# Eight sample queries copied to all partitions by transfers inside SBUF instead of selecting matrix products

## The chip, the cores and the metric

The kernel runs on one core of one Trainium2 chip. The time is that of the device for one execution, in microseconds (us); each time that stands for a kernel is the median of several runs. Besides, one execution was recorded by the hardware profiler, and all views and rows below are of that one.

## The reference

The reference is one inference step of a small decoder with two groups of tokens: a prompt of 512 rows and eight samples of one new token each. The first layer mixes by a gated convolution and by attention, the second by pooling, and each is followed by an expert retrieval (8 heads, 16 experts of 16,384 for each row). What the change touches is the attention of the eight samples. Each has its own cache of 1,024 key rows with 8 heads of 64; of them the last 128, and every fourth and sixteenth of the older ones, are read.

```python
def dilated_branch_sample(q, k_all, v_all, window, dil, wb):
    T = q.shape[1]
    n_back = window // dil
    idx = wb + jnp.arange(T)[:, None] - jnp.arange(n_back + 1)[None, :] * dil
    ...
    kg = k_all[:, idx]
    vg = v_all[:, idx]
    s = jnp.einsum('bthd,btjhd->bhtj', q, kg)
    ...
    o = jnp.einsum('bhtj,btjhd->bthd', p, vg) / den.transpose(0, 2, 1)[..., None]
```

So sample b's query, 512 numbers, is multiplied with 256 of its own key rows, and summed for each head.

## The kernel before

Rows lie on the 128 partitions. The prompt's four tiles of 128 rows are handled in two halves; the samples go with the first half. The kernel has an opening and a long stage of gathers. The **opening** does the first half: norm, projections, attention, output projection, the second norm, the queries and scores of the expert retrieval, and the first search. Then, for each tile and head, **the gathers** fetch 16 expert rows for every prompt row by an index that the search found, VectorE multiplies them with the row, ScalarE makes a gate of the product, and TensorE adds the gated rows up in PSUM. All other work (the second half, the second layer) is laid between the gathers by a table of time slots, the agenda. The opening is not in that table: its pieces are run in the order of a list (`whole_pieces`), and each engine goes through the list and does its part of a piece, so each engine's order is fixed, and engines wait for each other by semaphores.

In the opening the **attention loop** has 17 steps m. A step has a piece "attend" (TensorE: scores of head m+1, transposes of the probabilities of m, weighting of m-1; VectorE: mask and maximum of m+1), the exponentials on ScalarE, one chunk of a projection for the convolution (TensorE, 16 products, line 987; c chunks in steps 0 to 3, x chunks in 4 to 7, b chunks in 8 to 11), "count" (VectorE multiplies the probabilities of m+1), and in steps 0 to 7 a piece for sample m, here called "qrep".

A sample's query must meet keys that lie on all 128 partitions. The eight queries, copied by ScalarE into the rows `q_s` (partitions 0 to 7, 512 numbers each), are spread so: TensorE multiplies `q_s` with a selector `sel` that has ones in row b alone (`sample_query`, line 1056); this puts query b on all 128 partitions of a PSUM bank. VectorE then multiplies two key rows on each partition (one transfer of keys holds 256) with the bank (`sample_scored`, line 1773) and sums by head (line 1776), which counts up `k_scored`. PSUM has five banks that rotate over all such jobs (`psum_jobs`); a job waits till the job five before it has been emptied.

The keys of sample n come by three transfers (`load_kv`, lines 769 to 771), into four places in turn. Those of samples 4 to 7 go to the places of 0 to 3, and so wait on `k_scored`. All loads and stores of that time but the copies of the caches are issued by the sync engine, in order and on one queue: weight chunks of 1 MB in pairs (line 746), keys and values, stores (lines 727, 798). The copies from old caches to new ones (2 MB each) are issued by GpSimd on the other queue, when TensorE has reached certain pieces. After step 7, all eight sums done, TensorE transposes the samples' scores (line 1064).

Of the kernel before, what the change touches and what calls it, by code (L numbers as in the profile page):

```python
# [30 lines left out]
P = 128  # L31
# [4 lines left out]
B = 8  # L36
# [3 lines left out]
DA = NH * HD  # L40
# [59 lines left out]
def whole_pieces(l, b):  # L100
# [23 lines left out]
    if (l, b) == (0, 0):  # L124
# [17 lines left out]
        for m in range(BT * NH + 1):  # L142
            out.append((("attend", b, m), 0.9))
            out.append((("exp", b, m + 1), 0.9))
            if m == 8:
                out.append((("scored_sample",), 1))
                out.append((("tails", b), 1))
            if m < 12:
                out.append((gated[m], 2.8))
            if m == NH:  # L150
                out.append((("yT", b, 0), 0.3))
            out.append((("count", b, m + 1), 0.9))
            if m < 8:
                out.append((("qrep", m), 1))
            elif m == 8:
                out.append((("weighed",), 0))
            else:
                if m == 9:
                    out.append((("weights",), 1))
                for n in OUTPUTS_AT.get(m, ()):  # L160
                    out.append((("so", n), 1))
                if m == BT * NH - 1:
                    out.append((("masked",), 1))
                if m == BT * NH:
                    out.append((("gathered",), 1))
# [181 lines left out]
def jobs_of(piece):  # L347

    kind = piece[0]
    if kind in ("hT", "qa", "sa", "yT", "p", "v", "kn", "vn", "vs", "wo", "wt", "pp", "pps", "pl", "q", "sc"):  # L350
        return [piece]
    if kind == "small":
        return [("conv_state",), ("conv_w",)]
    if kind == "own":
        return [("kns",), ("qns",)]
    if kind == "tails":
        return [("us",)] if piece[1] == 0 else [("utail",)]
    if kind == "attend":
        b, m = piece[1:]
        out = []  # L360
        if m + 1 < BT * NH:
            out.append(("s", b, m + 1))
        if 0 <= m < BT * NH:
            out.append(("pT", b, m))
        if m == BT * NH:
            out.append(("yT", b, BT - 1))
        return out
    if kind == "qrep":
        return [piece]
    if kind in ("rep", "gain", "prow"):  # L370
        return [(kind, piece[1], half) for half in range(2)]
    if kind == "scored_sample":
        return [("ssT",)]
    if kind == "weights":
        return [("spT",)]
    return []
# [42 lines left out]
def build(nc, x_prompt, x_sample, state_conv, state_win_k, state_win_v, state_pool, norm_mix, w_in_ab,  # L419
# [5 lines left out]
    with ctx:  # L425
# [3 lines left out]
        def sem(name):  # L429
            return ctx.enter_context(nc.semaphore(name))  # L430
# [78 lines left out]
        def kv_rows(n):  # L509
# [16 lines left out]
        q_s, k_s, v_s, unew, v_own = (RING[:, o + n * DA:o + (n + 1) * DA] for n in range(5))  # L526
        qk_own = v_own
        o += 5 * DA
        sel = RING[:, o:o + B * P].rearrange("p (b n) -> p b n", b=B)
        o += B * P  # L530
        conv_rows = RING[0:3 * CA, o:o + P]
        conv_st_rows = RING[0:2 * B, o + P:o + P + DA]
        o += P + DA
# [33 lines left out]
        pT = [SC[:, b * BT * HC * NK:b * BT * HC * NK + BT * D].rearrange("p (t c n) -> p t c n", t=BT, c=KD)  # L567
              for b in range(2)]
        prev_rows = YTf[:, 2 * HT_N + 4 * NK:2 * HT_N + 4 * NK + D]
        poolw = KT[:, :, :].rearrange("p c n -> p (c n)").rearrange("p (g k n) -> p g k n", g=NG, k=2)  # L570
        pscale = VN[:, 0:2, :].rearrange("p a n -> p (a n)")
        pbias = VN[:, 2:4, :].rearrange("p a n -> p (a n)")
# [46 lines left out]
        row_rooted = sem("row_rooted")  # L619
        first_picked = sem("first_picked")  # L620
        rows_normed = sem("rows_normed")
        sel_ready = sem("sel_ready")
        own_scored = sem("own_scored")
        own_weighed = sem("own_weighed")
        max_ready = sem("max_ready")
# [28 lines left out]
        def bank(name):  # L654
            return PSUM[:, JOBS[name][0], :]

        def wait_full(eng, name):
            b, use = JOBS[name]
            eng.wait_ge(bank_full[b], use + 1)

        def emptied(ins, name):
            ins.then_inc(bank_emptied[JOBS[name][0]], 1)

        def wait_emptied(eng, name):
            b, use = JOBS[name]
            eng.wait_ge(bank_emptied[b], use + 1)
# [56 lines left out]
        def _(sp):  # L723
            stores = [0]
            def store(out, src):
                stores[0] += 16
                sp.dma_start(out, src).then_inc(stored, 16)
# [45 lines left out]
            def front(piece):  # L773
# [27 lines left out]
                if piece[0:3] == ("p", 0, "k") and piece[3] % 2 == 1:  # L801
                    load_kv(2 + piece[3] // 2)
                if piece == ("own",):
                    store(conv_sample[0, :, 0, :], state_conv[0, :, 1, :])
                    store(pool_sample[0, :, 0:PS - 1, :], state_pool[0, :, 1:PS, :])
                if piece == ("scored_sample",):
                    sp.dma_start(SKT[:, :, :], peer_subkeys[0]).then_inc(sk_loaded, 16)
                if kind == "qrep":
                    load_kv(piece[1] + NKV)
                    if piece[1] in (5, 7):  # L810
                        load_kv(3 * NKV + piece[1] // 2 - 2)
# [138 lines left out]
        def _(pe):  # L950
            opened = []

            def open_bank(name):
                b, use = JOBS[name]
                assert use == sum(JOBS[other][0] == b for other in opened), name
                opened.append(name)
                if use:
                    pe.wait_ge(bank_emptied[b], use)
                return PSUM[:, b, :]

            def close_bank(ins, name):
                ins.then_inc(bank_full[JOBS[name][0]], 1)
# [84 lines left out]
                    last = nc.tensor.matmul(out, masked[:, c * P:(c + 1) * P], by_sample, start=False, stop=True)  # L1047
                last.then_inc(sy_done, 1)

            def sample_query(b):  # L1050

                if b == 0:
                    wait_emptied(pe, ("qns",))
                    pe.wait_ge(sel_ready, 1)
                out = open_bank(("qrep", b))
                close_bank(nc.tensor.matmul(out[:, :], sel[0:B, b, :], q_s[0:B, :], start=True, stop=True), ("qrep", b))

            def sample_scores():

                pe.wait_ge(k_scored, B)  # L1060
# [101 lines left out]
            def front(piece):  # L1162
# [59 lines left out]
                    attend(b, m)  # L1222
                if kind == "yT":
                    turned(*piece[1:])
                if kind == "qrep":
                    sample_query(piece[1])
                if kind == "scored_sample":
                    sample_scores()
                if kind == "weights":
# [305 lines left out]
        def _(dve):  # L1535
# [89 lines left out]
                row_squares(t + 1)  # L1625
            row_by_row(0)
            dve.wait_ge(pool_consts, 2)
            V.tensor_copy(sel[0:B, :, :], ident[0:B, 0:B].unsqueeze(2).to_broadcast([B, B, P])).then_inc(sel_ready, 1)
            step(V.tensor_reduce(sel_b[:], ident[:].rearrange("p (h b) -> p b h", b=B),
                                 AX.X, ALU.add))  # L1630
            step(V.tensor_reduce(by_sample, ident[0:B * NH, 0:B * NH].rearrange("p (b h) -> p b h", b=B),
# [135 lines left out]
            def sample_scored(b):  # L1767

                dve.wait_ge(kv_loaded[b % NKV], 48 * (b // NKV + 1))
                wait_full(dve, ("qrep", b))  # L1770
                if b:
                    dve.wait_ge(k_scored, b)
                emptied(V.tensor_tensor(prod.rearrange("p (t n) -> p t n", t=2), kv[:, b % NKV, :, :],
                                        bank(("qrep", b)).unsqueeze(1).to_broadcast([P, 2, DA]), ALU.mult), ("qrep", b))
                wait_emptied(dve, ("qrep", b))
                V.tensor_reduce(S_all[:, :, b, :], prod.rearrange("p (t h d) -> p t h d", t=2, h=NH), AX.X,
                                ALU.add).then_inc(k_scored, 1)

# [104 lines left out]
            def front(piece):  # L1883
# [26 lines left out]
                    attend(*piece[1:])  # L1910
                if kind == "count" and piece[2] < BT * NH:
                    counted(*piece[1:])
                if kind == "qrep":
                    sample_scored(piece[1])
                if kind == "scored_sample":
                    sample_maximum()
# [276 lines left out]
```

## Time and profile before

| | |
|---|---|
| median of three runs | 2985.74 us (2985.22 to 2985.9) |
| the profiled execution | 2987.37 us |
| its span, first to last instruction | 2985.4 us |
| TensorE busy | 2590.8 us, 87% |
| VectorE busy | 2076.5 us, 70% |
| ScalarE busy | 1281.4 us, 43% |
| DMA, moved over the span | 1213.29 MB, 406 GB/s |
| mean granted TensorE clock | 0.972 |

The span runs from the first to the last instruction; the execution's own time has some 2 us around it. Busy times are sums over instructions that partly lie beside each other, so they say which engine has much to do, not which one ends last. For that there is the chain of waits: it starts from the last instruction and goes back, at each step to what released it. A row of it has a start, a length and what ran. Lines (L1056) are those of the kernel before. The names in a row are the buffers written and read; RING, SC and H are large areas of SBUF that hold many things in turn (in the opening RING holds keys, queries and the second weight pairs, SC the half's queries and scores).

### The profile page before, as it was taken

The numbers are of one execution on the slowest core, as the hardware profiler recorded it, in microseconds if no ns is written. First come the engines' busy times: TensorE is split into PE (matmuls) and PEld (weight loads), VectorE is DVE, ScalarE is ACT, GpSimd is POOL, SyncE is SP. The second block draws the span as 40 slices with busy tenths as digits, with TensorE's granted clock in tenths as the row PEclk, the third lists the DMA queues.
The fourth block names the chain that finished last, engine by engine and source line by source line (L and its number), as shares of the span: only waits on it lengthen the run. The fifth ranks groups of instructions, "written<-read, shape, count | busy, mean of one in ns | idle before, by whom it ended". The sixth has DMA issues, their size and how long they took to land.

```text
span 2985.4 us, 26394 instructions
## 1 busy us (share of the span) xinstructions
PE 2590.8 (87%) x7285; PEld 1273.1 (43%) x7285; DVE 2076.5 (70%) x4938; ACT 1281.4 (43%) x3753; POOL 1220.2 (41%) x1104
## 2 busy tenths in 40 slices
PE   8999998999988888888888888888999978777787
PEld 6675564555544443334444334333444422222222
DVE  2657766887767667776667677777666766677666
ACT  2113445555434435444444444445443444444444
POOL 2013543444444434444444444445334444444442
PEclk9999999999999999999999999999999999999999
DMA  9979999999999999999999999999999999999997
GB/s 354 353 276 388 396 421 415 422 398 406 421 421 421 421 421 394 421 420 421 422 421 421 411 409 410 421 421 419 417 421 420 409 422 411 421 417 418 407 415 330
DMA packets 174565, 1213.29 MB, mean 406 GB/s; under 512 B 19685, under 2 KB 20721, under 8 KB 32843
## 3 DMA queue, kind: packets, MB, share of 16 engines
q0 software_dynamic: 155904, 1124.11, 91.5%
q1 hardware_dynamic: 18515, 87.51, 7.5%
q8 instruction: 58, 0.95, 0.1%
q14 instruction: 88, 0.72, 0.1%
HBM read 1206.90 MB, written 38.37 MB: 417 GB/s over the span
## 4 chain that ended last, share of the span: by engine, by line
DMA 45%; PE 36%; DVE 8%; ACT 6%; issue 3%; POOL 1%; ACTq 0%; POOLq 0%; DVEq 0%
DMA RING<-in_peer_uv,idx 44%; PE PSUM L1308 22%; PE PSUM L987 10%; DVE RING L2039 4%; ACT diag L1509 2%; ACT L1500 1%; PE PSUM L998 1%; ACT gate L1505 1%; DMA RING<-in_peer_uv,pidx 1%; POOL RING L935 1%; PE PSUM L969 1%; ACT act_h L1500 1%; ACT L1488 1%; PE PSUM L1296 1%; PE PSUM L1086 0%
## 5 line engine op out<-in xcount | busy, mean ns | idle before, releaser
L1308 PE MATMUL PSUM<-RING,diag 128*128 128x512 f32 (+1 forms) x4032 | 1957.3, 622 | 359.6 <-ACT diag L1509 353.3
L935 POOL DMA_INDIRECT RING<-in_peer_uv,idx x1024 | 1168.5, 1141 | 1550.3 <-PE PSUM L1308 1426.8
L2039 DVE CUSTOM_DVE_ANT_0 RING<-RING,H 128x1024 f32<-128x1024 f32 x1032 | 1262.3, 1224 | 703.3 <-DMA RING<-in_peer_uv,idx 697.5
L1308 PEld LDWEIGHTS PSUM<-RING,diag 128*128 128x128 f32 (+1 forms) x4032 | 731.5, 193 | 1425.7 <-ACT diag L1509 788.7
L1500 ACT ACTIVATE act_h<-dots 128x1 f32<-128x1 f32 x1040 | 208.1, 200 | 1108.7 <-DVE dots L2039 1107.1
L1509 ACT ACTIVATE diag<-ident,gate 128x128 f32<-128x128 f32 x992 | 398.3, 402 | 33.1 <-PE PSUM L1308 0.6
L987 PE MATMUL PSUM<-HT,WCH 128*128 128x256 f32 (+2 forms) x1408 | 334.0, 384 | 1.4 <-ACT HT L1361 1.3
L1505 ACT ACTIVATE gate<-act_h,ex 128x1 f32<-128x1 f32 x992 | 292.1, 294 | 32.3
L987 PEld LDWEIGHTS PSUM<-HT,WCH 128*128 128x128 f32 x1408 | 265.1, 192 | 93.6 <-issue 61.7
L1500 ACT ACT_TABLE_LOAD x90 | 115.5, 1283 | 5.6 <-DVE dots L2039 4.0
L1361 ACT ACTIVATE YT<-PSUM 128x256 f32<-128x256 f32 (+4 forms) x70 | 27.3, 390 | 173.9 <-PE PSUM L987 157.4
L2039 DVE DVE_READ_ACCUMULATOR2_ANT dots<- 128x1 f32 x1040 | 85.3, 82 | 0.0
L1488 ACT ACT_TABLE_LOAD x66 | 84.7, 1283 | 1.2
L1380 ACT ACTIVATE H<-H,negm 128x128 f32<-128x128 f32 (+3 forms) x32 | 18.0, 562 | 98.7 <-DVE negm L1741 98.6
L1296 PEld LDWEIGHTS PSUM<-SKT,YT 128*128 128x128 f32 (+1 forms) x316 | 41.4, 172 | 34.2 <-issue 29.9
L969 PE MATMUL PSUM<-ident,H 128*128 128x128 f32 (+1 forms) x200 | 33.9, 290 | 18.0 <-POOL POOL_STATE_M L884 9.7
L1296 PE MATMUL PSUM<-SKT,YT 128*128 128x128 f32 (+1 forms) x316 | 49.2, 278 | 0.0
L924 POOL DMA_DIRECT2D out_win_v_sample<-in_state_win_v x16 | 9.8, 617 | 92.9 <-PE PSUM L987 59.9
L987 PE MATMUL PSUM<-HT,RING 128*128 128x264 f32 x192 | 46.9, 402 | 0.0
L2017 DVE TENSOR_TENSOR onehot<-cij,iota 128x512 f32<-128x512 uint32 x65 | 44.6, 687 | 0.0
L2020 DVE TENSOR_TENSOR onehot<-onehot,si 128x512 f32<-128x512 f32 x65 | 44.6, 685 | 0.0
L2022 DVE TENSOR_REDUCE picked<-onehot 128x32 f32<-128x512 f32 x65 | 44.2, 680 | 0.0
(265 smaller groups left out, 1535.4 us busy)
## 6 DMA issues: line engine op xcount, KB each, us to landing
WCH<-in_peer_wq SPq DMA_DIRECT2D x28, 1024.0 KB, 9.1
WCH<-in_w_in_ab SPq DMA_DIRECT2D x18, 1024.0 KB, 9.6
RING<-in_peer_uv,idx POOLq DMA_INDIRECT x1024, 15.0
out_win_k_sample<-in_state_win_k POOLq DMA_DIRECT2D x8, 2016.0 KB, 12.0
out_win_v_sample<-in_state_win_v POOLq DMA_DIRECT2D x8, 2016.0 KB, 11.0
RING<-in_w_in_ab SPq DMA_DIRECT2D x6, 1024.0 KB, 11.8
WCH<-in_w_out_ab SPq DMA_DIRECT2D x6, 1024.0 KB, 9.6
X<-in_x_prompt SPq DMA_DIRECT2D x4, 512.0 KB, 4.4
```

The costliest lines, as they stand in the source:

```text
L935: pool.indirect_dma_start(rows[:, use % SLOTS, :], None, peer_uv.rearrange("l e n -> (l e) n"), bass.IndirectOffsetOnAxis(ap=at, axis=0),) ...
L969: last = nc.tensor.transpose(out[0:cols, n * width:n * width + rows], src, ident[0:rows, 0:rows])
L987: last = nc.tensor.matmul(out[:, lo:width], w[k], rows[:, k, lo:width], start=(k == 0), stop=(k == KD - 1))
L1296: last = nc.tensor.matmul(out[0:m, j * P:(j + 1) * P], qp[:, hc % 2, j * P:j * P + m], SKT[:, hc, :], start=True, stop=True)
L1308: last = nc.tensor.matmul(PSUM[0:out_n, accumulator(n) + half, :], diag[:, at % DIAGS, 0:out_n], rows[:, use % SLOTS, D + half * 512:D + h ...
L1488: nc.scalar.activation(ex[:, par, :], cs[:, par, :], ACT.Exp, bias=ncs[:, par:par + 1], accum_out=exsum[:, par:par + 1]).then_inc(gates_ex ...
L1500: chain(nc.scalar.activation(act_h[:, st, column], dots[:, st, column], ACT.Gelu))
L1505: chain(nc.scalar.activation(gate[:, st, column], act_h[:, st, column], ACT.Copy, scale=weight))
L1509: nc.scalar.activation(diag[:, at % DIAGS, 0:n], selector, ACT.Copy, scale=gate[:, st, column]).then_inc(diag_ready, 1)
L2017: left(V.tensor_tensor(onehot[:], cij[:].unsqueeze(3).to_broadcast([P, 2, TOP, TOP]), iota16[:].unsqueeze(1).unsqueeze(1).to_broadcast([P, ...
L2020: left(V.tensor_tensor(onehot[:], onehot[:], si[:].unsqueeze(2).to_broadcast([P, 2, TOP, TOP]), ALU.mult))
L2039: V.tensor_tensor_reduce(out=u, in0=u, in1=row, scale=1.0, scalar=0.0, op0=ALU.mult, op1=ALU.add, accum_out=dots[:, tau % SETS, k:k + 1]). ...
```

## The change

The selecting products go, and with them the selector `sel`, its semaphore, and the eight jobs of the PSUM rotation. In the piece "own" the sync engine now waits till ScalarE has copied the queries, and issues eight transfers. Transfer b reads row b of `q_s` 128 times and writes it to all partitions of `q_rows[:, b, :]`, a free part of SC. It counts up a semaphore of its own, and sample b's product on VectorE waits for that and reads the query from there. The piece "qrep" is now called "step" and holds only VectorE's part and the loads of keys.

```diff
             if m < 8:
-                out.append((("qrep", m), 1))
+                out.append((("step", m), 0.1))
...
+        q_rows = SC[:, 0:B * DA].rearrange("p (b n) -> p b n", b=B)
...
                 if piece == ("own",):
+                    wait_emptied(sp, ("qns",))
+                    for b in range(B):
+                        sp.dma_start(q_rows[:, b, :], q_s[b:b + 1, :].unsqueeze(1).to_broadcast([1, P, DA])).then_inc(q_spread[b], 16)
                     store(conv_sample[0, :, 0, :], state_conv[0, :, 1, :])
                     store(pool_sample[0, :, 0:PS - 1, :], state_pool[0, :, 1:PS, :])
...
-                out = open_bank(("qrep", b))
-                close_bank(nc.tensor.matmul(out[:, :], sel[0:B, b, :], q_s[0:B, :], start=True, stop=True), ("qrep", b))
...
-            V.tensor_copy(sel[0:B, :, :], ident[0:B, 0:B].unsqueeze(2).to_broadcast([B, B, P])).then_inc(sel_ready, 1)
...
                 dve.wait_ge(kv_loaded[b % NKV], 48 * (b // NKV + 1))
-                wait_full(dve, ("qrep", b))
+                dve.wait_ge(q_spread[b], 16)
                 if b:
                     dve.wait_ge(k_scored, b)
-                emptied(V.tensor_tensor(prod.rearrange("p (t n) -> p t n", t=2), kv[:, b % NKV, :, :],
-                                        bank(("qrep", b)).unsqueeze(1).to_broadcast([P, 2, DA]), ALU.mult), ("qrep", b))
-                wait_emptied(dve, ("qrep", b))
+                step(V.tensor_tensor(prod.rearrange("p (t n) -> p t n", t=2), kv[:, b % NKV, :, :],
+                                     q_rows[:, b, :].unsqueeze(1).to_broadcast([P, 2, DA]), ALU.mult))
```

On the sync engine, between the last pair of weights that it loads ahead of the attention loop (WCH<-in_w_in_ab) and the keys of sample 4 (RING<-in_state_win_k, the first three rows that wait on `k_scored`), the order before is:

```order
L746 DMA WCH<-in_w_in_ab 128x2048 [waits bank_full3]
L798 DMA out_win_k_prompt<-SC 128x512 [waits bank_emptied4]
L798 DMA out_win_k_prompt<-SC 128x512 [waits bank_emptied0]
L727 DMA out_conv_sample<-in_state_conv 8x512
L727 DMA out_pool_sample<-in_state_pool 8x14336
L727 DMA out_win_v_prompt<-VN 128x512 [waits bank_emptied3]
L727 DMA out_win_v_prompt<-VN 128x512 [waits bank_emptied4]
L769 DMA RING<-in_state_win_k 128x512 [waits k_scored]
```

And now, at the same place (the eight new transfers are the rows SC<-RING):

```order
L743 DMA WCH<-in_w_in_ab 128x2048 [waits bank_full3]
L795 DMA out_win_k_prompt<-SC 128x512 [waits bank_emptied4]
L795 DMA out_win_k_prompt<-SC 128x512 [waits bank_emptied0]
L803 DMA SC<-RING 128x1x512 [waits bank_emptied2]
L803 DMA SC<-RING 128x1x512 x7
L724 DMA out_conv_sample<-in_state_conv 8x512
L724 DMA out_pool_sample<-in_state_pool 8x14336
L724 DMA out_win_v_prompt<-VN 128x512 [waits bank_emptied3]
L724 DMA out_win_v_prompt<-VN 128x512 [waits bank_emptied4]
L766 DMA RING<-in_state_win_k 128x512 [waits k_scored]
```

The eight transfers stand behind the key stores, and ahead of four other stores and of the keys of sample 4.

On TensorE, steps 0 and 1 of the attention loop (L987 the chunk, L1008 the scores, L969 and L1019 transposes and weighting) are before:

```order
L987 MATMUL PSUM<-HT,RING 128x264 x8
L1056 MATMUL PSUM<-RING 128x512
L1008 MATMUL PSUM<-KT,SC 128x128
L969 MATMUL PSUM<-ident,H 128x128
L1019 MATMUL PSUM<-VN,H 128x64
L987 MATMUL PSUM<-HT,RING 128x264 x8
L1056 MATMUL PSUM<-RING 128x512
```

And now:

```order
L987 MATMUL PSUM<-HT,RING 128x264 x8
L1008 MATMUL PSUM<-KT,SC 128x128
L969 MATMUL PSUM<-ident,H 128x128
L1019 MATMUL PSUM<-VN,H 128x64
L987 MATMUL PSUM<-HT,RING 128x264 x8
L1008 MATMUL PSUM<-KT,SC 128x128
```

The scores of the next head follow the chunk at once. (In the trace a product of this type appears as two instructions.) VectorE's order is as before, less the copy that made the selector; its product now waits on `q_spread0` to `q_spread7` in place of the banks.

## Rows read from the trace of the kernel before

**Rows 1.** The page: span, queue of the gathers, chain by line

```profile
span 2985.4 us, 26394 instructions
...
q0 software_dynamic: 155904, 1124.11, 91.5%
...
DMA RING<-in_peer_uv,idx 44%; PE PSUM L1308 22%; PE PSUM L987 10%; DVE RING L2039 4%; ACT diag L1509 2%; ACT L1500 1%; PE PSUM L998 1%; ACT gate L1505 1%; DMA RING<-in_peer_uv,pidx 1%; POOL RING L935 1%; PE PSUM L969 1%; ACT act_h L1500 1%; ACT L1488 1%; PE PSUM L1296 1%; PE PSUM L1086 0%
```

**Rows 2.** Chain of waits, 60 to 80 us: start, length, what

```profile
61.75 0.93 ACT RING L1361 x2
...
66.69 5.06 PE PSUM L987 x16
71.74 1.05 PE PSUM L1056 x2
...
78.72 0.26 PE PSUM L969
```

**Rows 3.** Chain of waits, 88 to 100 us

```profile
95.26 0.26 PE PSUM L969
...
95.69 3.62 PE PSUM L987 x16
99.30 1.05 PE PSUM L1056 x2
```

**Rows 4.** Chain of waits, 104 to 123 us

```profile
110.54 0.60 PE PSUM L1056
...
111.47 0.01 DVE den L1748
...
111.68 1.23 DVE RING L1773
...
112.94 1.23 DVE SC L1776
...
114.21 0.64 PE PSUM L1064 x2
```

**Rows 5.** Timeline of SP, 60 to 65 us: start, time to issue, what

```profile
60.22 0.35 SPq L746 DMA_DIRECT2D WCH<-in_w_in_ab  x1
61.28 0.90 SPq L798 DMA_DIRECT2D out_win_k_prompt<-SC  x2
```

**Rows 6.** DMA issues at 60.2 and 61.3 us: KB, us to landing

```profile
WCH<-in_w_in_ab SPq DMA_DIRECT2D x1, 1024.0 KB, 14.3
...
out_win_k_prompt<-SC SPq DMA_DIRECT2D x1, 256.0 KB, 14.2
```

**Rows 7.** DMA queue: packets, MB, share of 16 engines; 2975:2977, then 2983:2985.4

```profile
q1 hardware_dynamic: 144, 0.52, 64.5%
...
out_y_prompt<-H SPq DMA_DIRECT2D x1, 512.0 KB
...
q1 hardware_dynamic: 16, 0.03, 9.7%
...
out_y_sample<-H SPq DMA_DIRECT2D x1, 32.0 KB
```

**Rows 8.** Timeline of VectorE, 99 to 101 us

```profile
99.41 0.42 DVE L1698 TENSOR_TENSOR SC<-PSUM,SC 128x256 f32<-128x256 f32 x1 [1.28 <-PE PSUM L987]
...
100.03 0.08 DVE L1748 DVE_READ_ACCUMULATOR2_ANT den<- 128x1 f32 x1
```

**Rows 9.** Timeline of VectorE, 60 to 80 us

```profile
72.90 1.22 DVE L1773 TENSOR_TENSOR RING<-RING,PSUM 128x1024 f32<-128x1024 f32 x1 [5.26 <-PE PSUM L1056]
...
76.77 0.08 DVE L1748 DVE_READ_ACCUMULATOR2_ANT den<- 128x1 f32 x1
```

**Rows 10.** The page's groups: VectorE's product with two SBUF inputs

```profile
L2039 DVE CUSTOM_DVE_ANT_0 RING<-RING,H 128x1024 f32<-128x1024 f32 x1032 | 1262.3, 1224 | 703.3 <-DMA RING<-in_peer_uv,idx 697.5
```

**Rows 11.** Stretches: busy time by engine, granted clock, DMA share, GB/s

```profile
64.00:66.00 2.00, 0.38 (x4) 0.18 (x4) 1.22 (x6) 1.79 (x3) 0.00 (x0) 1.00 1.03 434
66.00:70.00 4.00, 3.79 (x10) 3.03 (x11) 1.10 (x7) 0.40 (x1) 0.00 (x0) 0.57 1.00 419
```

More of the change, by code:

```diff
@@ L367, in jobs_of @@
         return out
-    if kind == "qrep":
-        return [piece]
     if kind in ("rep", "gain", "prow"):
@@ L528, in build @@
         o += 5 * DA
-        sel = RING[:, o:o + B * P].rearrange("p (b n) -> p b n", b=B)
-        o += B * P
         conv_rows = RING[0:3 * CA, o:o + P]
@@ L621, in build @@
         rows_normed = sem("rows_normed")
-        sel_ready = sem("sel_ready")
+        q_spread = [sem(f"q_spread{n}") for n in range(B)]
         own_scored = sem("own_scored")
@@ L807, in front @@
                     sp.dma_start(SKT[:, :, :], peer_subkeys[0]).then_inc(sk_loaded, 16)
-                if kind == "qrep":
+                if kind == "step":
                     load_kv(piece[1] + NKV)
@@ L1048, in gather_heads @@
                 last.then_inc(sy_done, 1)
[L1050 to L1054, printed above, removed]
-                out = open_bank(("qrep", b))
-                close_bank(nc.tensor.matmul(out[:, :], sel[0:B, b, :], q_s[0:B, :], start=True, stop=True), ("qrep", b))
             def sample_scores():
@@ L1224, in front @@
                     turned(*piece[1:])
-                if kind == "qrep":
-                    sample_query(piece[1])
                 if kind == "scored_sample":
@@ L1912, in front @@
                     counted(*piece[1:])
-                if kind == "qrep":
+                if kind == "step":
                     sample_scored(piece[1])
```

## Prediction

> **What bounds the kernel now.** I read the page first. Its chain of waits gives 44% of the span to the gathers of expert rows, and the gathers' queue holds the DMA engines 91.5% of the time [rows 1]. The gather stage starts only when the opening (attention of the first half, then the first search, to about 231 us) is done, and nothing in it can start sooner than its first index. So a microsecond gained or lost in the opening moves the end by a microsecond, unless the opening hides it.
>
> Second, the chain of waits in the opening, 60 to 120 us. It lies on TensorE nearly throughout: each step of the attention loop carries one weight chunk (3.62 us, line 987) and one pair of L1056 of 1.05 us, the selecting product [rows 2, 3]. The reader should see that L1056 is on the chain at each of the eight steps. At the last step the chain leaves TensorE for VectorE (product L1773, sum L1776) and comes back at 114.21 [rows 4].
>
> Third, the DMA queues, since the change moves the work there. The sync engine issues the last chunk load of that time at 60.22 and the two key stores from 61.28 [rows 5]; they land 14.3 and 14.2 us later [rows 6], so a transfer issued behind them finds a full queue until about 75. Fourth, the only transfer of the trace that reads a few neighbouring partitions of SBUF and nothing else beside it: the store of the samples' output at the very end [rows 7].
>
> **The change part by part.** *Removed: eight selecting products.* Seven take 1.05 us of the chain and the eighth 0.60 of it [rows 2, 3, 4], together 7.95 us. Not all comes back. In steps 4 to 7 VectorE takes up a projection chunk (L1698) before it can multiply the probabilities that TensorE transposes next: the chunk ends at 99.30, L1748's accumulator is read by 100.11 [rows 3, 8], so 0.81 us pass in which TensorE now has only the 0.42 us of the next scores. The least period there is 0.81 + 0.43 (transposes and weighting, 95.26 to 95.69) + 3.62 = 4.86 us against 5.51 (71.74 to 99.30 are five steps), so 0.65 a step, not 1.05. In step 7 the path goes over VectorE anyway: its product could start when the accumulator is read at 111.48 instead of 111.68, which gives 0.2 [rows 4]. The most that the removal can give is 4 x 1.05 + 3 x 0.65 + 0.2 = 6.35 us.
>
> *Removed: the selector's copy (one VectorE instruction at 12 us).* Nothing waits for it. *Removed: eight uses of the rotating PSUM banks.* Every job still follows the fifth one before it, except three transposes much later, where the job before is long empty. Nothing either way. The weight of 0.1 instead of 1 changes no time slot, since these pieces are in the opening, which is run in order without the agenda.
>
> *Changed: the product reads the query from SBUF instead of PSUM.* 1.22 us now [rows 9]; the 128x1024 product with two SBUF inputs (L2039) takes 1.224 [rows 10]. Nothing.
>
> *Added: eight transfers, each of 128 rows of 2 KB, all 128 read from one row of one partition.* They are issued once ScalarE has copied the queries, at 62.68 [rows 2], behind the stores above, and sample b's product now waits for transfer b. No row shows such a transfer, so bounds. Low: 256 KB over all sixteen engines at the gathers' rate. That queue moved 1124.11 MB in 91.5% of sixteen engines' span [rows 1], 25.7 GB/s an engine, 412 GB/s in all: 0.64 us each. High: one partition feeds its sixteen readers no faster than one engine can move, 262,144 B / 25.7 GB/s = 10.2 us each. The nearest row decides between them. The last store reads 4 KB from each of partitions 0 to 7 with eight engines: 16 packets (eight are completions of a few ns) took 9.7% of sixteen engines in the 2.4 us to the end of the span, 3.8 us, so 0.47 us a packet of 4 KB; the same packets from 128 partitions took 64.5% of 16 x 2 us, 20.6 us for 128, 0.16 each [rows 7]. So eight engines on eight neighbouring partitions slowed each other by 2.9. Four sharing one outlet of one engine's rate would take up to 0.64 us each, eight sharing one 1.28; 0.47 fits two outlets of four, started one after the other. Its destination is HBM, but so is that of the quick ones. Sixteen engines on one partition are the extreme of this, so I take 10.2 us.
>
> The Trainium skill (SBUF — State Buffer, "Door 1: The DMA port swizzle") says that a transfer's rate depends on how many of sixteen ports its partitions reach, puts partitions 0 to 3 on one and 4 to 7 on another, and measured 27.6 GB/s for partitions 0 to 3. By that figure a transfer would take 9.5 us and the forecast below would be some 6 us lower; the trace agrees so far as eight packets can show it.
>
> *The sum.* The first transfer starts when the stores ahead have gone, about 75. Eight at 10.2 us, one after the other, since the queue is served in order: the last lands at 156.6. Samples 0 to 3 find their keys loaded; the products pace with the transfers (10.2 us against the 2.4 they need). But the keys of sample 4 are loaded into the place of sample 0 after its sums, at 75 + 10.2 + 2.4 = 88, in the same queue, behind all eight transfers and 976 KB of stores. Those and the 512 KB of keys go at 412 GB/s, 3.7 us: they land at 160.3. That wait takes the place of the removed products, and behind it on VectorE stand the next scores and probabilities, so TensorE stops two steps later. From there steps 4 to 7 run at 4.86: 160.3 + 3 x 4.86 + 2.44 (product and sum) = 177.3. TensorE has stood still then; after 64 to 66, where it worked 0.38 us of 2, the clock fell to its lower level, 1.2 of 2.4 GHz, for most of the next 4 us (0.57 granted) [rows 11], and that chunk took 5.06 instead of 3.62 [rows 2, 3]. I add one such 1.44: 178.8 against 114.17, when the last sum ends now [rows 4]. So +64.6 us. What follows is the same work in the same order, and at that point no cover is left: the weights of the later chunks stand in the queue before or beside the keys and are needed later. The profiled execution took 2987.37 us around its span of 2985.4; its own time becomes 3052. It lies 1.63 above the median of the three runs, 2985.74, and the same step on the median gives 3050, the predicted time.
>
> **Rivals.** *Full rate: no change.* Each transfer takes 0.64 us. Then the first lands at about 76.2, 0.7 behind the key stores (61.28 + 14.2 = 75.5) [rows 5, 6]. Its product starts 3.3 us later than the 72.90 of now, and the probabilities that TensorE transposes in step 2 come at 76.85 + 3.3 = 80.15 [rows 9], where TensorE without its first two products would want them at 78.72 - 2.1 = 76.62 [rows 2]. It ends up 1.4 late there, and gains 2 x 1.05 + 3 x 0.65 + 0.2 = 4.25 afterwards: 2.8 faster, 2983, inside 0.2% (6 us, about what a measurement of this kernel can tell from no change). For it: 128 rows can be shared out over all sixteen engines, and the loads in rows 6 queue without a slow packet being needed to explain them. Against: rows 7. It decides below some 2.1 us a transfer, where the 64.6 of the sum is used up (8.1 us less for each of eight). The Trainium skill (SBUF — State Buffer, "Summary: rules for kernel authors") gives 436 GB/s as the rate for SBUF to SBUF; by that rule each would take 0.6 us and this rival would be the result. No run here shows it yet. A gain over 0.2% needs, beside the full rate, the first transfer past the queue by 72, and even then has 6.35 us at most.
>
> *In between.* The outlet serves several readers at once, 2 to 7 us a transfer. Each us less than 10.2 takes 8 us from the sum: 5 us gives 64.6 - 41.6 = +23, 3009; at 2.5 us it is +3, 2989. For it: the shared packets in rows 7 were slowed by 2.9 and not by the full four.
>
> *Worse.* The slow packets also hold the engines against the cache copies on the other queue, or a partition gives sixteen readers half an engine's rate: 15 to 20 us a transfer, +100 to +145, 3090 to 3130. For it: rows 6, where store and load already queue for 14 us. Against: the copies use other places and finish before the stop.
>
> **Chances.** One outlet (3020 to 3075): 0.70. Full rate: 0.15, of which 0.02 over 0.2% faster. In between: 0.09, of which 0.02 within 0.2%. Worse: 0.06. So slower 0.83, same 0.15, faster 0.02. The range holds the first case, nearly all that lies between and the lower part of the worst: 3000 to 3095, leaving out some 0.20. The forecast's own range is 3020 to 3075 (6.4 to 13.3 us a transfer, the rest as above).
>
> **What would show it.** The product of sample 0 should wait for its transfer till about 85 us, the next three follow at 10 us; the DMA row should show few GB/s moved while the engines are busy from 75 to 157; sample 4's product should wait for its keys to about 160, and TensorE should idle some 30 us before. The gather stage should be as long as before. Steps of 0.6 us between the landings, or keys of sample 4 landing before 100, would prove the forecast wrong.

## The result and the profile after

The change makes the kernel slower: 3045.65 us (median of 6 runs, 3042.15 to 3048.03) against 2985.8 us (6 runs beside them, 2985.22 to 2987.28), a ratio of 1.020, interval 1.019 to 1.021. The forecast was 3050 with a range of 3000 to 3095. Its end was right to 4 us; one of its steps was not.

The page of the changed kernel, the lines that answer to [rows 1]: span, and the two DMA queues (packets, MB, share of sixteen engines).

```profile
span 3044.7 us, 26368 instructions
...
q0 software_dynamic: 155904, 1124.11, 89.7%
q1 hardware_dynamic: 19667, 89.61, 9.1%
```

The gathers move the same bytes in the same packets; the span is 59.3 us longer, and all of it lies before them: VectorE multiplies the first gathered row at 293.29 us instead of 232.25. Where it lies is seen in the chain of waits of the changed kernel, 60 to 180 us (start, length, what), which answers to [rows 2 to 4]:

```profile
61.78 0.94 ACT RING L1351 x2
...
62.74 0.60 SPq L803
...
71.00 15.62 SPq L803
...
86.66 15.28 SPq L724
...
102.00 14.39 SPq L724
...
116.43 11.79 SPq L724
...
128.27 7.47 SPq L724
...
135.79 3.30 SPq L766
...
140.45 14.94 DMA RING<-in_state_win_k
...
155.41 1.24 DVE RING L1762
...
160.21 6.08 PE PSUM L987 x16
...
174.66 0.41 PE PSUM L1056 x2
```

Up to 61.78 the two chains agree to 0.03 us. Then TensorE, on the chain nearly throughout before, is gone from it for 97 us. In its place stands SPq, the sync engine's sequencer, which takes up to 15.6 us to issue one transfer (L803 the eighth of the new ones, L724 the stores behind them, L766 the first keys of sample 4). Last comes the transfer of those keys, then the four products that are left. TensorE starts the transposes of the samples' scores (L1056 here, L1064 before) at 174.66 instead of 114.21 [rows 4]: 60.45 us later, of which 59.3 arrive at the end of the span.

VectorE's timeline of the changed kernel, its products of queries and keys (start, length, what; in brackets the idle time before it and what ended it):

```profile
82.96 1.22 DVE L1762 TENSOR_TENSOR RING<-RING,SC 128x1024 f32<-128x1024 f32 x1 [15.29 <-DMA SC<-RING]
...
92.58 1.23 DVE L1762 TENSOR_TENSOR RING<-RING,SC 128x1024 f32<-128x1024 f32 x1 [5.67 <-issue]
...
102.19 1.23 DVE L1762 TENSOR_TENSOR RING<-RING,SC 128x1024 f32<-128x1024 f32 x1 [5.66 <-issue]
...
109.40 1.22 DVE L1762 TENSOR_TENSOR RING<-RING,SC 128x1024 f32<-128x1024 f32 x1 [3.25 <-issue]
...
155.41 1.23 DVE L1762 TENSOR_TENSOR RING<-RING,SC 128x1024 f32<-128x1024 f32 x1 [42.06 <-DMA RING<-in_state_win_k]
...
172.13 1.22 DVE L1762 TENSOR_TENSOR RING<-RING,SC 128x1024 f32<-128x1024 f32 x1
```

Two waits show. The products of samples 0 to 3 follow their transfers, 9.6, 9.6 and 7.2 us apart, where before they were 5.5 apart. Then sample 4's product waits 42.06 us for keys. The product itself takes 1.22 us, as from PSUM [rows 9].

The DMA issues of the changed kernel, of 62.7 to 62.8 us and of 76 to 96 us (packets, MB, share of sixteen engines by queue; then for each kind of issue KB and us from issue to landing):

```profile
SC<-RING SPq DMA_DIRECT2D x1, 256.0 KB, 20.1
...
DMA packets 296, 0.54 MB, mean 27 GB/s; under 512 B 32, under 2 KB 32, under 8 KB 296
...
q1 hardware_dynamic: 296, 0.54, 89.6%
...
out_win_k_sample<-in_state_win_k POOLq DMA_DIRECT2D x1, 2016.0 KB, 62.6
SC<-RING SPq DMA_DIRECT2D x1, 256.0 KB, 71.4
```

The sixteen engines are busy 89.6% of the time and move 27 GB/s. The 32 smallest packets are completions, so the other 264 take 16 x 20 x 0.896 / 264 = 1.09 us each for 2 KB. The first transfer lands at 62.74 + 20.1 = 82.8, the eighth at 71.00 + 71.4 = 142.4; the same rows of the other six give 92.5, 102.1, 109.4, 119.1, 128.9 and 138.5. A copy of a cache on GpSimd's queue, issued in that time (at 76.8), needs 62.6 us (11.1 before, the median of three); nothing waits for it on the chain. All 296 packets of the stretch are the sync engine's: the copy moved none before 98 us.

### The profile page after: what moved, and what is told of

The parts are those of the page before. It is cut to its first block, busy times and chain, and to the rows that moved or that the text cites. A ratio compares the mean times of both kernels' runs of the same rounds, so it can differ in the third digit from the quotient of the medians.

```text
span 3044.7 us, 26368 instructions
## 1 busy us (share of the span) xinstructions
PE 2593.9 (85%) x7269; PEld 1282.0 (42%) x7269; DVE 2076.5 (68%) x4937; ACT 1280.0 (42%) x3753; POOL 1231.6 (40%) x1104
## 4 chain that ended last, share of the span: by engine, by line
DMA 44%; PE 35%; DVE 7%; ACT 6%; issue 3%; SPq 3%; POOL 1%; DVEq 0%; POOLq 0%; ACTq 0%
DMA RING<-in_peer_uv,idx 43%; PE PSUM L1298 22%; PE PSUM L987 9%; DVE RING L2027 4%; SPq L724 2%; ACT diag L1499 2%; ACT L1490 1%; PE PSUM L998 1%; ACT gate L1495 1%; DMA RING<-in_peer_uv,pidx 1%; POOL RING L935 1%; PE PSUM L969 1%; SPq L803 1%; ACT act_h L1490 1%; ACT L1478 1%
## 5 line engine op out<-in xcount | busy, mean ns | idle before, releaser
L935 POOL DMA_INDIRECT RING<-in_peer_uv,idx x1024 | 1182.9, 1155 | 1533.9 <-PE PSUM L1298 1411.2
L987 PE MATMUL PSUM<-HT,WCH 128*128 128x256 f32 (+2 forms) x1408 | 337.8, 387 | 1.6 <-ACT HT L1351 1.4
L987 PEld LDWEIGHTS PSUM<-HT,WCH 128*128 128x128 f32 x1408 | 267.8, 194 | 95.5 <-issue 62.3
L969 PE MATMUL PSUM<-ident,H 128*128 128x128 f32 (+1 forms) x200 | 34.9, 296 | 76.5 <-DVE den L1737 62.6
L969 PEld LDWEIGHTS PSUM<-ident,H 128*128 128x128 f32 (+1 forms) x200 | 24.3, 154 | 104.8 <-DVE den L1737 70.6
L1762 DVE TENSOR_TENSOR RING<-RING,SC 128x1024 f32<-128x1024 f32 x8 | 9.8, 1225 | 75.4 <-DMA RING<-in_state_win_k 45.6
L924 POOL DMA_DIRECT2D out_win_k_sample<-in_state_win_k x16 | 10.0, 631 | 123.1 <-PE PSUM L987 80.1
L987 PE MATMUL PSUM<-HT,RING 128*128 128x264 f32 x192 | 51.8, 432 | 0.0
```

The lines of the kernel that those rows point to most:

```text
L935: pool.indirect_dma_start(rows[:, use % SLOTS, :], None, peer_uv.rearrange("l e n -> (l e) n"), bass.IndirectOffsetOnAxis(ap=at, axis=0),) ...
L969: last = nc.tensor.transpose(out[0:cols, n * width:n * width + rows], src, ident[0:rows, 0:rows])
L987: last = nc.tensor.matmul(out[:, lo:width], w[k], rows[:, k, lo:width], start=(k == 0), stop=(k == KD - 1))
```

## Experiments

The theories at the start. *One outlet*: a transfer that reads one partition 128 times is slow by its source. *Inside SBUF*: any transfer from SBUF to SBUF is. *One address*: reading one row 128 times is. And for the keys of sample 4: they are late by their *place* in the sync engine's queue, or because the slow packets hold the *engines* against every queue. Seven runs are single executions beside one of the kernel before on the same chip (2985.14 for the first four, 2987.1 for the two queues and the unread transfers); only large differences are read from them.

**The source spread over 128 partitions.** Each transfer reads 128 partitions of the prompt's rows (the samples' scores are then of other numbers).

```diff
-  sp.dma_start(q_rows[:, b, :], q_s[b:b + 1, :].unsqueeze(1).to_broadcast([1, P, DA])).then_inc(q_spread[b], 16)
+  sp.dma_start(q_rows[:, b, :], X[:, 1, 0:DA]).then_inc(q_spread[b], 16)
```

> The same eight transfers, same bytes, same rows written, same place on the sync engine's queue; but each reads 2 KB from each of the 128 partitions (the prompt's first tile) instead of one partition's row 128 times. The samples' attention so works on the prompt's rows and not on the queries. Theory 'one outlet' (what one partition gives to all its readers limits a transfer): 0.6 to 1.3 us a transfer, the first lands near 76 us, the last before 85, sample 4's keys in time; total 2983 to 2992 us. Rival 'inside SBUF' (a transfer that reads and writes SBUF is this slow from anywhere): 9 to 10 us each, total about 3045.

Measured: 2986.67 us. Its DMA engines from 74 to 84 us, then its chain of waits:

```profile
DMA packets 1253, 4.03 MB, mean 403 GB/s; under 512 B 125, under 2 KB 129, under 8 KB 1237
```

```profile
60.35 15.11 DMA SC<-X
...
75.55 1.24 DVE RING L1762
...
79.56 0.47 PE PSUM L969
...
80.42 5.86 PE PSUM L987 x16
...
114.14 0.41 PE PSUM L1056 x2
```

The eight land from 75.5 to 83.4 us, 1.1 apart, while the other queue moves its own data beside them; at the 403 GB/s of all queues together a transfer of 256 KB would be 0.65 us. So the source decides, and "inside SBUF" falls. This is the prediction's rival of the full rate, with its condition fulfilled, and it gains nothing: the first transfer waits for the full queue until 75.5, TensorE stands still till 79.56 and its next chunk takes 5.86 us instead of 3.62. The Trainium skill (SBUF — State Buffer, "Summary: rules for kernel authors") gives 436 GB/s for SBUF to SBUF. This trace has 403 with sources on 128 partitions, other transfers among it, and the changed kernel's has 27 with one.

**The source one row of HBM.** Each transfer reads one row of the samples' input 128 times (scores of other numbers again).

```diff
-  sp.dma_start(q_rows[:, b, :], q_s[b:b + 1, :].unsqueeze(1).to_broadcast([1, P, DA])).then_inc(q_spread[b], 16)
+  sp.dma_start(q_rows[:, b, :], x_sample[b, :, 0:DA].to_broadcast([P, DA])).then_inc(q_spread[b], 16)
```

> The same eight transfers, but each reads one 2 KB row of HBM (half of the sample's input row) 128 times; the samples' attention works on that and not on the queries. Theory 'one outlet' (the limit is the SBUF partition's): an HBM row read 128 times is quick, 0.6 to 1.5 us each, total 2983 to 2992 us. Rival 'one address' (sixteen engines at one row are slow wherever it lies): 9 us each or more, total about 3045 or above.

Measured: 2996.49 us. All eight landed from 78.5 to 90.3, so "one address" falls too; what is left is the one partition. The time over the kernel before comes from elsewhere. In part it is a later key load, as its chain of waits shows: the keys of sample 7 took 20.5 us.

```profile
94.50 20.54 DMA RING<-in_state_win_k
...
115.07 1.24 DVE RING L1762
```

That does not make all of the 11 us: the transposes start 3.4 us later than before (117.60) and the first gathered row is multiplied 4.9 later (237.14). The rest lies in the gathers: from there to the end of the span it is 2757.6 us here, and 2749.7 to 2753.2 in the other traces. Whether the transfers have to do with that, one execution does not tell.

**The transfers on GpSimd's queue.** The same transfers, issued by GpSimd ahead of its sixth cache copy; the sync engine's queue is free of them.

```diff
-  wait_emptied(sp, ("qns",))
-  for b in range(B):
-      sp.dma_start(q_rows[:, b, :], q_s[b:b + 1, :].unsqueeze(1).to_broadcast([1, P, DA])).then_inc(q_spread[b], 16)
...
+  wait_emptied(pool, ("qns",))
+  for s in range(0, 8):
+      pool.dma_start(q_rows[:, s, :], q_s[s:s + 1, :].unsqueeze(1).to_broadcast([1, P, DA])).then_inc(q_spread[s], 16)
```

> The eight transfers as changed, but issued by GpSimd on its own queue, between the fifth and the sixth copy of a cache, so that the sync engine's queue (key loads, weights, stores) has none of them. Theory 'outlet and queue': a transfer still takes 9.6 us, the last lands near 140, and the key loads of samples 4 to 7 arrive ahead of them, so the last sum ends at about 145 to 150 instead of 174.6: total 3014 to 3024 us. Rival 'queue alone' (the loss is only that keys stand behind the transfers): total below 2995. Rival 'rate alone' (the place in the queue does not matter): total about 3045.

Measured: 3044.02 us. Its timeline of the sync engine (start, time to issue, what) and the issues from 60 to 150 us:

```profile
86.34 0.34 SPq L766 DMA_DIRECT2D RING<-in_state_win_k  x1
86.73 13.45 SPq L767 DMA_DIRECT2D RING<-in_state_win_k  x1
100.22 8.91 SPq L768 DMA_DIRECT2D RING<-in_state_win_k  x1
```

```profile
SC<-RING POOLq DMA_DIRECT2D x8, 256.0 KB, 50.8
```

The three loads of sample 4's keys are now issued from 86.3 on, with no slow transfer ahead of them on their queue. Yet the second and third take the sync engine 13.45 and 8.91 us to issue, and sample 4's product starts only at 146.94. The place in the queue is not what costs. That was my own step, and it falls: the sums of all samples end only 4.0 us sooner than in the changed kernel.

**Transfers for samples 0 to 3 alone.** Samples 4 to 7 keep their selecting products.

```diff
-  for b in range(B):
+  for b in range(4):
...
+  return [("qrep", piece[1])] if piece[1] >= 4 else []
```

> Transfers for samples 0 to 3 only; samples 4 to 7 have the selecting products of before. The theory's sum with four transfers in place of eight: last of the four lands near 110, the sync engine gets through its stores earlier, sample 4's keys land near 120, then steps at 5.5 us: last sum near 140, +26, total 3006 to 3018 us. If the loss were a fixed price of having such transfers in the queue at all: about 3045. If only the first transfer's wait counted: below 2995.

Measured: 3014.82 us, inside the range. VectorE's timeline, products of samples 3 and 4:

```profile
107.41 1.23 DVE L1782 TENSOR_TENSOR RING<-RING,SC 128x1024 f32<-128x1024 f32 x1 [1.29 <-issue]
...
121.86 1.22 DVE L1782 TENSOR_TENSOR RING<-RING,PSUM 128x1024 f32<-128x1024 f32 x1 [7.95 <-DMA RING<-in_state_win_k]
```

The cost goes with the number of transfers: 29.7 us for four, 59.9 for eight. The keys of sample 4 land 14 us after the last transfer, as in the changed kernel (13.0).

**Transfers that no product reads.** The kernel before, with its selecting products, and the eight transfers added; VectorE waits for them after the eight sums.

```diff
+  wait_emptied(sp, ("qns",))
+  for b in range(B):
+      sp.dma_start(q_rows[:, b, :], q_s[b:b + 1, :].unsqueeze(1).to_broadcast([1, P, DA])).then_inc(q_spread[b], 16)
...
+  for n in range(B):
+      dve.wait_ge(q_spread[n], 16)
```

> The kernel before, selecting products and all, to which the eight transfers are added at the same place; no product reads them, only the samples' maximum, after the eight sums, waits until all have landed. If the slow packets hold the DMA engines (theory after the run on GpSimd's queue), the keys of sample 4 land at about 150 to 156 although no product waits for a transfer, and the time is 3040 to 3050, as with the change. If what costs is that the products wait for their transfers, the keys of sample 4 land below 100, only the maximum waits (to about 143, after the sums at 114), and the time is at most 29 us over the kernel before, 3005 to 3016.

Measured: 3045.02 us, the time of the changed kernel. Its timeline of VectorE, products of samples 3 and 4, and its DMA engines from 78 to 96 us:

```profile
87.03 1.22 DVE L1778 TENSOR_TENSOR RING<-RING,PSUM 128x1024 f32<-128x1024 f32 x1 [1.56 <-issue]
...
151.16 1.22 DVE L1778 TENSOR_TENSOR RING<-RING,PSUM 128x1024 f32<-128x1024 f32 x1 [58.96 <-DMA RING<-in_state_win_k]
```

```profile
DMA packets 267, 0.49 MB, mean 27 GB/s; under 512 B 28, under 2 KB 28, under 8 KB 267
```

This settles the mechanism. The first four products run at the old pace, none waits for a transfer, and the fifth waits 59 us for keys. The waits that the change put on the products cost nothing of their own; the cost is that next to nothing else gets through the DMA engines while 2 MB leave so narrow an outlet.

**Two queues, two groups of partitions.** Samples 0 to 3 (partitions 0 to 3) on the sync engine's queue, 4 to 7 (partitions 4 to 7) on GpSimd's.

```diff
-  for b in range(B):
+  for b in range(B // 2):
...
+  for s in range(4, 8):
+      pool.dma_start(q_rows[:, s, :], q_s[s:s + 1, :].unsqueeze(1).to_broadcast([1, P, DA])).then_inc(q_spread[s], 16)
```

> The changed kernel, with the transfers of samples 4 to 7 (from partitions 4 to 7) issued by GpSimd on the other queue, at the same time as those of samples 0 to 3 (from partitions 0 to 3) by the sync engine. If partitions 0 to 3 and 4 to 7 have two outlets, both rows of four run beside each other at 9.6 us each, the last lands at about 113 to 118, the keys of sample 4 soon after, and the time is 3012 to 3025. If the engines, and not the outlet of the partition, limit such a transfer, four and four share them and the last lands at about 142 as with the change, time 3040 to 3050.

**Two queues, one group.** As before, but GpSimd's transfers read partitions 0 to 3 as well.

```diff
-      pool.dma_start(q_rows[:, s, :], q_s[s:s + 1, :].unsqueeze(1).to_broadcast([1, P, DA])).then_inc(q_spread[s], 16)
+      pool.dma_start(q_rows[:, s, :], q_s[s % 4:s % 4 + 1, :].unsqueeze(1).to_broadcast([1, P, DA])).then_inc(q_spread[s], 16)
```

> As the run with two queues, but the transfers of samples 4 to 7 read partitions 0 to 3 too (so those samples are scored with the queries of samples 0 to 3). If partitions 0 to 3 share one outlet, two queues give nothing: the last lands at about 142 and the time is 3040 to 3050. If each partition has its own limit, or each queue has, this is as quick as the run with two queues, 3012 to 3025.

Measured: 3030.12 with two groups, 3051.59 with one. The two kernels differ in the source partitions alone, so partitions 0 to 3 have an outlet of their own beside that of 4 to 7. Nor has each partition its own: with one group, from 88 to 96 us, GpSimd's second transfer read partition 1 while the sync engine's first read partition 0, and both queues together moved 27 GB/s. The fourth transfer of the sync engine, issue to landing, with two groups (issued at 62.19) and with one (64.64):

```profile
SC<-RING SPq DMA_DIRECT2D x1, 256.0 KB, 65.7
```

```profile
SC<-RING SPq DMA_DIRECT2D x1, 256.0 KB, 83.7
```

The last landings are 127.9 and 148.3. With two groups I had expected 113 to 118 and at most 3025; that was missed. With one I had expected 142 and at most 3050, and it came 6 us later and just above. The queues with two groups, 84 to 96 us, show why:

```profile
q0 software_dynamic: 99, 0.33, 94.7%
q1 hardware_dynamic: 99, 0.18, 3.9%
```

In that stretch the sync engine's queue (q1) still holds the prompt's key stores, which are quick: 99 packets took 3.9% of the engines' time. GpSimd's slow packets took 94.7%. But both queues got exactly 99 packets: a quick queue advances one packet for each slow one. So the sync engine's slow transfers came up only at about 99, when three of GpSimd's four were over, and the two outlets ran side by side only for GpSimd's fourth (99.9 to 108). The Trainium skill (DMA: Bandwidth & Descriptors, "Queues, rings and completion order") states that an engine takes turns among the queues packet by packet. The equal counts agree; the copy that moved nothing from 76.8 to 98 us in the changed kernel does not.

**No spreading at all.** The kernel before without selecting products and without transfers; VectorE reads the prompt's rows where the query would be (scores of other numbers).

```diff
-  if kind == "qrep":
-      sample_query(piece[1])
...
-  emptied(V.tensor_tensor(prod.rearrange("p (t n) -> p t n", t=2), kv[:, b % NKV, :, :],
-                          bank(("qrep", b)).unsqueeze(1).to_broadcast([P, 2, DA]), ALU.mult), ("qrep", b))
+  step(V.tensor_tensor(prod.rearrange("p (t n) -> p t n", t=2), kv[:, b % NKV, :, :],
+                       X[:, 1, 0:DA].unsqueeze(1).to_broadcast([P, 2, DA]), ALU.mult))
```

> The kernel before without the eight selecting products and without any transfer in their place: the samples' product on VectorE reads a part of the prompt's rows where the query would be (so the samples' scores are of other numbers). It prices the removal alone. By the prediction's term it gives at most 6.35 us: 2979 to 2982. If the chunk loads, the keys or VectorE hold the attention loop at the same pace anyway, nothing comes back: 2984 to 2987.

Measured over 11 runs: 2979.6 us against 2985.54, a ratio of 0.998, interval 0.9971 to 0.9989. The removal alone is worth 5.9 us (3.3 to 8.7), which agrees with the prediction's "at most 6.35".

**The round trip through HBM.** ScalarE stores the queries to HBM, GpSimd loads each row back to all partitions; nothing is left out.

```diff
+  nc.scalar.dma_start(y_sample[:, 0, 0:DA], q_s[0:B, :]).then_inc(q_out, 16)
...
+  pool.wait_ge(q_out, 16)
+  for s in range(0, 8):
+      pool.dma_start(q_rows[:, s, :], y_sample[s, :, 0:DA].to_broadcast([P, DA])).then_inc(q_spread[s], 16)
```

> A version that computes all: ScalarE stores the eight queries to the memory of the samples' output in HBM as soon as it has copied them, and GpSimd's queue then loads each row back onto 128 partitions; no selecting products. The transfers no longer read one partition's SBUF 128 times, so by the outlet theory they land in under 2 us each, all before about 92, and the products wait some 10 us at most: 2984 to 2998, near the run that broadcast a row of HBM (2996), less if GpSimd's queue leaves the sync engine's keys alone. If the writing of 128 rows on 128 partitions in small packets were what is slow, it would be as with the change, 3040 to 3050.

Measured over 11 runs: 2988.65 against 2985.54, ratio 1.001, interval 1.000 to 1.0019. Nearly all of the change's cost is gone, yet it is no better than the kernel before. Its chain of waits has the price of the round trip, 5.2 us out and 11.4 back, ahead of the first product:

```profile
63.49 5.21 DMA out_y_sample<-RING
...
68.98 11.40 DMA SC<-out_y_sample
...
80.47 1.24 DVE RING L1766
```

**Three products, five round trips; two and six.** If only that first wait cost, keeping the first selecting products should hide it (the second version has 2 in place of 3).

```diff
+  return [("qrep", piece[1])] if piece[1] < 3 else []
...
+  pool.wait_ge(q_out, 16)
+  for s in range(3, 8):
+      pool.dma_start(q_rows[:, s, :], y_sample[s, :, 0:DA].to_broadcast([P, DA])).then_inc(q_spread[s], 16)
```

> A version that computes all: samples 0 to 2 keep their selecting products on TensorE, and samples 3 to 7 get their queries over HBM as in the round trip (there the first load landed at 80.4, while the product of sample 3 is wanted at about 84 here). If the round trip cost only by the wait of its first products, that wait is gone and the steps 3 to 7 run at the period of the kernel without the products (4.76 and 4 x 4.98 instead of 5.51: 2.9 us less): 2981 to 2984. If the 1.25 MB of loads hold up the keys and the values behind them, this is lost again: 2986 to 2990.

> The same with only samples 0 and 1 on TensorE and samples 2 to 7 over HBM. If the first load lands at 80.4 as in the round trip, the product of sample 2 (wanted at about 80.3) just meets it, and one more product is saved: 2980 to 2984, 0.7 us under the version with three products. If it waits, 2984 to 2988, and then the wait of the first product is what decides.

Measured over 11 runs each: 2986.5 and 2985.72 against 2985.35, ratio 1.0004 for both, intervals 0.9995 to 1.0014 and 0.9995 to 1.0013: no change. The gain of the version with three is lost as its second theory said, by keys and values that come late, and mostly by the values, as its chain of waits shows:

```profile
89.84 18.16 DMA RING<-in_state_win_k
...
110.56 0.41 PE PSUM L1071 x2
...
127.79 21.75 DMA RING<-in_state_win_v
```

The keys of sample 7 take 18.2 us, and yet the transposes (here L1071) start at 110.56, 3.65 us ahead of the kernel before; 1.9 of that it had already at 61 us, ahead of the attention loop. Then a transfer of values takes 21.8 us, TensorE waits 2.7 for it, and the first gathered row is multiplied at 232.97, 0.7 later than before. In the version with two no product waits for its query, so the wait that its second theory named is not what decides there; the keys of sample 7 take 20.0 us.

One row each of the stretches (busy time by engine, clock, DMA share, GB/s): the kernel before, 72 to 108 us, then the kernel without spreading, 72 to 104:

```profile
72.00:108.00 36.00, 36.00 (x151) 24.71 (x150) 23.53 (x53) 5.24 (x21) 3.67 (x6) 1.00 0.94 353
```

```profile
72.00:104.00 32.00, 30.71 (x140) 23.76 (x140) 21.71 (x52) 4.94 (x19) 3.67 (x6) 1.00 1.02 393
```

Before, TensorE is busy all the time and the DMA engines 0.94 of it. Without the products the loop is quicker and the engines are full (1.02). So, as far as a busy share can say it, the loop has a second bound right behind TensorE. That the 1.25 to 2 MB of loads are what takes back TensorE's gain is read from this and from the late keys; it was not tried apart. No version that computes all beats the kernel before.

## Why the prediction was right, and which step was not

*One outlet: right.* 10.2 us a transfer was taken from bounds of 0.64 to 10.2 by [rows 7]. The landings are 9.6 to 9.8 apart, except that the fourth comes 7.2 after the third and the eighth 3.9 after the seventh; the mean over all is (142.4 - 82.8) / 7 = 8.5. Those two are the last from partitions 0 to 3 and from 4 to 7, and with unread transfers the same two come early (5.9 and 3.6); why was not tried. The source decides (128 partitions: landings 1.1 us apart; one row of HBM: quick; partitions 0 to 3 against both groups: 21 us of difference). The Trainium skill (SBUF — State Buffer, "Door 1: The DMA port swizzle") has 27.6 GB/s for partitions 0 to 3; the trace has 27. By that figure the forecast would have been some 3044, an estimate.

*The last landing: 142.4 instead of 156.6.* Of the 14.2 us, the first landing makes 2.4 (82.8 instead of 85.2), the five regular steps 2.5, and the two short ones, which the prediction did not have, 9.3.

*The keys of sample 4 behind the transfers in the sync engine's queue, 3.7 us after the last: wrong.* This is the step that failed. The keys were not issued at 88 to queue up there. The sync engine itself was stuck in issuing, up to 15.6 us for one transfer, and came to the keys at 135.8; they landed at 155.4, 13.0 us after the last transfer. The 3.7 us counted only the 1.5 MB of that one queue. The DMA engines of the changed kernel, 142.4 to 155.4, had more to move:

```profile
DMA packets 1335, 4.96 MB, mean 382 GB/s; under 512 B 167, under 2 KB 185, under 8 KB 1176
...
q1 hardware_dynamic: 916, 2.68, 57.5%
q0 software_dynamic: 419, 2.28, 42.3%
```

Nearly half of it is GpSimd's copies (q0), one held up since 102.8 and the next; that their share is what makes 13.0 of 3.7 is read from these lines and was not tried apart. Nor is the order in the queue the cause: on GpSimd's queue, with nothing slow ahead of the keys, the time is the same. The rule is the one that the prediction kept for its rival "worse": slow packets hold the engines against every queue. So the last landing was put 14.2 us too late and the keys 9.3 too close behind it. That the two misses left only 4.9 us (160.3 against 155.4) is luck.

*Products waiting for transfers: there, but worth nothing by themselves* (3045.02 with no product waiting). The prediction had the keys as what ends last, and that is right; it gave the four paced products as the way there, and they are not needed for it.

*Steps 4 to 7: 18.5 us predicted, 19.2 measured* (155.4 to 174.6). The clock's part was larger than the 1.44 us taken from [rows 2, 3]: after the standstill the chunk took 6.08 instead of 3.62, so 2.46. From 144 to 155, where TensorE ran nothing, the changed kernel's row of stretches has a granted clock of 0.50, the lower level:

```profile
144.00:155.00 11.00, 0.00 (x0) 0.00 (x0) 0.00 (x0) 0.00 (x0) 1.22 (x2) 0.50 1.01 392
```

*The removal at most 6.35 us: right* (5.9 by the kernel without spreading). Its trace has less a step than the term: 4.76 us in steps 0 to 3 and 4.98 in 4 to 7, so 0.75 and 0.53 instead of 1.05 and 0.65. *The rest one to one: right* (60.45 us at the transposes, 59.3 in the span, 59.85 in the medians).

*The full rate as a rival*: its condition was tried by the 128 sources. It had 2983 and was measured at 2986.67 in one execution, no change, as it said.

## What to carry to other kernels

A transfer that copies one partition to all is bound by that partition's outlet, here 27 GB/s or 9.6 us for 256 KB, and while it ran, another queue got at most one packet for each of its slow ones: price it by what it blocks, not by who reads it. To see it in a profile, look for a high DMA share beside few GB/s. And before a product is moved from an engine to the DMA queues, look whether those are the next bound: here they stood at 0.94 before and were full as soon as TensorE was relieved.

## What the runs showed that was not expected

- An engine that issues transfers can itself stand still: the sync engine took 15.6 us to issue the eighth transfer and 7.5 to 15.3 for each of the four stores behind it. In the run with unread transfers seven went out with at most 3.0 us each and the eighth took 13.25.
- Two queues share an engine by count of packets, not by time: 99 and 99 packets, 94.7% and 3.9% of the time. In the changed kernel it was worse: the copy issued at 76.8 moved nothing for 21 us; why was not settled.
- A row of HBM read 128 times has no such outlet: eight transfers landed within 12 us. But the same loads made keys behind them late, 20.5 us; why they did so more than the transfers from 128 partitions (product of sample 7 at 111.61 there, without a wait) was not settled.
